# First two key chunks interleaved over the tiles of x, behind twenty full-height products of two values

## The chip, the cores and the metric

The kernel runs on one core of a Trainium2 chip. The metric is the device time in microseconds of one execution. It is a single program in which five engines run instruction streams of their own and meet at semaphores: TensorE (PE, with its weight loads shown as PEld), VectorE (DVE), ScalarE (ACT), GpSimd (POOL) and SyncE (SP, which here only issues DMAs).

## The reference, cut to what matters

Two layers of a decoder run over 512 prompt positions and 8 single-token samples, 520 columns in all, with a model width of 1024. Layer 0 mixes with an mLSTM memory, layer 1 with windowed attention; each has a gated ConvFFN and a per-layer embedding term. The change touches only the very start, the first projection of layer 0:

```
def rmsnorm(x, g):
    xf = x.astype(jnp.float32)
    y = xf * lax.rsqrt(jnp.mean(xf * xf, axis=-1, keepdims=True) + EPS)
    return (y * g.astype(jnp.float32)).astype(x.dtype)

ap = rmsnorm(hp, g_pre_mix[i])
...
proj = xn @ w_in          # q, k, v, o and eight gate columns (4 input, 4 forget)
```

## The kernel before, in words

The activations stand transposed in SBUF, as eight tiles `h[:, k, :]` (k from 0 to 7) of 128 model rows by 520 columns. Weights come in chunks: one chunk is the 1024 x 128 slice of a weight matrix that makes 128 output rows, laid out as eight blocks of 128 x 128, one for each tile of x (512 KB). The stage "kv" has twelve chunks; every later stage follows the same pattern.

Products keep near-float32 accuracy by a split. ScalarE copies a weight chunk to a rounded type (`wH`, type F32R) in `high`, VectorE makes the remainder (`wL`) in `low`; x gets the same (`xH`, times the norm's gain, and `xL`). `product` (lines 1152 to 1156) then issues six matmuls for one chunk and one tile: high by high, high by low, low by high, each for two halves of 260 columns. A chunk is 48 matmuls. All of these have F32R operands, and each stands in the profile as one MATMUL. Where the operands are of type F32, one call in the kernel stands as two MATMULs.

The norm's factor is applied after the product. So the products start on unnormalised x, and TensorE also sums the squares (line 1287: sixteen calls, F32, in four column groups of 32; then line 1295: two full F32 calls against ones). ScalarE takes the root (L816), VectorE the reciprocal (L1849), and only then the finished chunks are read out of PSUM. The gate columns are separate small F32 matmuls (`gate_parts`, L1230: `wg`, 32 columns, against `h`, two calls for each tile), collected with L1303 after the root.

The order on TensorE at the start is written out by hand: twelve matmuls on zeros (L1267: `kst`, 72 partitions, F32R, 260 columns), which wait for a memset on POOL (L622); the gate parts of tiles 0 and 1; chunk 0's `first_pair` (tiles 0 and 1, L1242 to L1254), tiles 2 to 7 of chunk 0; then chunk 1 (tiles 0 to 3), the squares, the gate parts of tiles 2 to 7, chunk 1 again (tiles 4 and 5), the full sum of squares, chunk 1 (tiles 6 and 7), tile 0 of chunk 2, the gate rows, the rest of chunk 2, and the chunks 3 to 11.

The DMAs that feed this are on two queues. SyncE's: x tile 0, tile 1, tile 2, the second half of chunk 0, tiles 3 and 4, tiles 5 to 7, chunk 1 whole, chunk 2, the constants, and then chunk 3, which waits until chunk 0 is done, as they share a slot of the ring of three (the raw weights lie where `wL` of the same slot is made). ScalarE's: the gains, then the first half of chunk 0. POOL holds its own first DMAs back until chunk 1 is in.

The tile `cring` (two blocks of 128 x 1024, type F32) is filled by POOL only after chunks 2 and 3 are done (L631) and is idle before that.

Of the kernel before, what the change touches and what calls it, by code (L numbers as in the profile page):

```python
# [5 lines left out]
F32 = mybir.dt.float32  # L6
# [7 lines left out]
P = 128  # L14
D = 1024
KT = D // P
# [34 lines left out]
CHUNK0, SLOT, USED, BEFORE = {}, {}, {}, {}  # L51
NRING, NEXTRA = 3, 5
FIRST, BESIDE = 7, 5
LASTQ = COUNT["qkv"] - 1
# [79 lines left out]
def build(nc, g):  # L134
    with ExitStack() as ctx:
# [19 lines left out]
        def sem(name):  # L155
            return ctx.enter_context(nc.semaphore(name))
# [94 lines left out]
        cring = ml("cring", [P, 2, NH, DV])  # L251
        cfin = ml("cfin", [P, NH, DV + 1])
        state = [cv[:, 0:DV + 1], cv[:, DV + 1:2 * (DV + 1)], state2[:]]
        ytok = [at(f"ytok{i}", [P, NB, DV], xL_at + (4 + 2 * i) * T * 4) for i in range(2)]
# [75 lines left out]
        s_psum, s_psumr = sem("pre_squares_by_group"), sem("pre_squares_by_group_read")  # L330
        s_raw0, s_high0, s_low0 = sem("first_weights_in"), sem("first_weights_high"), sem("first_weights_low")
        s_mm, s_read = sem("chunk_done"), sem("tile_read")
# [8 lines left out]
        s_silu, s_gated, s_hh, s_hid = sem("silu_done"), sem("gated"), sem("hid_high"), sem("hid_ready")  # L341
        s_x_rest = sem("x_rest_in")
        s_zero, s_stok, s_st_t = sem("stacks_zero"), sem("num_rows"), sem("num_turned")
# [129 lines left out]

        first_weights, front_in = g.weights["kv"][0, :, 0:KT // 2 * P], g.front

        @block.sync
        def _(sp):
            sp.dma_start(h[:, 0, :], g.x[:, 0, :]).then_inc(s_x, 16)
            sp.dma_start(h[:, 1, :], g.x[:, 1, :]).then_inc(s_x_tile[0], 16)
            sp.dma_start(h[:, 2, :], g.x[:, 2, :]).then_inc(s_x_tile[1], 16)  # L480
            sp.dma_start(raw[0][:, KT // 2 * P:KT * P], g.weights["kv"][0, :, KT // 2 * P:KT * P]).then_inc(s_raw[0], 16)
            sp.dma_start(h[:, 3:5, :], g.x[:, 3:5, :]).then_inc(s_x_mid, 16)
            sp.dma_start(h[:, 5:KT, :], g.x[:, 5:KT, :]).then_inc(s_x_rest, 16)
            sp.dma_start(raw[1][:, 0:KT * P], g.weights["kv"][1]).then_inc(s_raw[1], 16)

# [132 lines left out]
        @block.gpsimd  # L618
        def _(pool):
            nc.gpsimd.memset(wg[:], 0.0).then_inc(s_wg0, 1)  # L620
            nc.gpsimd.memset(eps[:], EPS).then_inc(s_eps, 1)
            nc.gpsimd.memset(kst[:].bitcast(F32), 0.0).then_inc(s_zero, 1)  # L622
            nc.gpsimd.memset(vst3[:].bitcast(F32), 0.0).then_inc(s_zero, 1)
            nc.gpsimd.memset(vtok[:, :, :, DV:DV + 1], 1.0).then_inc(s_zero, 1)
            pool.wait_ge(s_raw[1], 16)
            pool.dma_start(gbias[0:GATE2 + NH, :], g.gate_bias).then_inc(s_gb, 16)
# [99 lines left out]
        def _(act):  # L726
            chain = Chain(act, s_act)

            def high(stage, k):

                c = CHUNK0[stage] + k
                j, n = SLOT[c], depth(c) * P
                act.wait_ge(s_raw[j], 16 * USED[c])
                nc.scalar.activation(wH[j][:, 0:n], raw[j][:, 0:n], ACT.Copy).then_inc(s_high, 1)  # L734
# [48 lines left out]

            def first_high(half):

                act.wait_ge(s_raw[0] if half else s_raw0, 16)
                part = slice(half * KT // 2 * P, (half + 1) * KT // 2 * P)
                nc.scalar.activation(wH[0][:, part], raw[0][:, part], ACT.Copy).then_inc(s_high if half else s_high0, 1)

            act.dma_start(front[:], front_in).then_inc(s_gain, 16)  # L790
            act.dma_start(raw[0][:, 0:KT // 2 * P], first_weights).then_inc(s_raw0, 16)
            load_sqrt()
            act.wait_ge(s_gain, 16)
            for k in range(KT):
                if k == 0:
                    act.wait_ge(s_x, 16)
                if k == 1:
                    first_high(0)
                if k in (1, 2):
                    act.wait_ge(s_x_tile[k - 1], 16)  # L800
                if k == 3:
                    first_high(1)
                    act.wait_ge(s_x_mid, 16)
                if k == 5:
# [3 lines left out]
            high("kv", 1)  # L808
            for k in range(KT // 2):
                nc.scalar.activation(squares[:, k, :], h[:, k, :], ACT.Square).then_inc(s_sq, 1)  # L810
            high("kv", 2)
            act.wait_ge(s_part, 1)
            nc.scalar.activation(gpart[:], side[:, 0, 0:HT], ACT.Copy).then_inc(s_gpart, 1)
# [333 lines left out]
        def _(pe):  # L1147
# [18 lines left out]
            def weights_ready(c):  # L1166
                pe.wait_ge(s_low, c + 1)
# [66 lines left out]
            def first_pair(c):  # L1234

                wh, wl = ([t[SLOT[c]][:, k * P:k * P + P] for k in range(2)] for t in (wH, wL))
                out = bank("kv", c)
                for k in range(2):
                    if c == 0:
                        pe.wait_ge(s_xh, k + 1)  # L1240
                    for q in range(2):
                        nc.tensor.matmul(out[:, q, 0:HT], wh[k], xH[:, k, tokens(q)], start=k == 0, stop=False)  # L1242
                for k in range(2):
                    if c == 0:
                        pe.wait_ge(s_xr, k + 1)
                    for q in range(2):
                        nc.tensor.matmul(out[:, q, 0:HT], wh[k], xL[:, k, tokens(q)], start=False, stop=False)
                    if k == 0:
                        if c == 0:
                            pe.wait_ge(s_low0, 1)  # L1250
                        else:
                            weights_ready(c)
                    for q in range(2):
                        nc.tensor.matmul(out[:, q, 0:HT], wl[k], xH[:, k, tokens(q)], start=False, stop=False)  # L1254
# [21 lines left out]
            first_chunk(0, 2, KT // 2)  # L1276
            weights_ready(0)
            first_chunk(0, KT // 2, KT)
            pe.wait_ge(s_high, 2)
            first_pair(1)  # L1280
            first_chunk(1, 2, KT // 2)
            pe.wait_ge(s_const, 16)
            pe.wait_ge(s_sq, KT)
            for q in range(2):
                for k in range(KT):
                    j = k % 4
                    nc.tensor.matmul(sums[32 * j:32 * j + 32, q, 0:HT], ones[:, 0:32], squares[:, k, tokens(q)],
                                     start=(k < 4), stop=(k >= 4), skip_group_check=True)
# [547 lines left out]
        def _(dve):  # L1836
# [74 lines left out]

            def first_low(half):

                dve.wait_ge(s_high if half else s_high0, 1)
                part = slice(half * KT // 2 * P, (half + 1) * KT // 2 * P)
                nc.vector.tensor_tensor(wL[0][:, part], raw[0][:, part], wH[0][:, part].bitcast(F32), ALU.subtract
                                        ).then_inc(s_low if half else s_low0, 1)
# [6 lines left out]
            for k in range(KT):  # L1924
                if k == 1:
                    first_low(0)
                if k == 3:
                    first_low(1)
# [4 lines left out]
            low("kv", 1)  # L1933
            for k in range(KT // 2, KT):
                nc.vector.tensor_tensor(squares[:, k, :], h[:, k, :], h[:, k, :], ALU.mult).then_inc(s_sq, 1)
# [764 lines left out]
```

## Time and profile before

| | us |
|---|---|
| median of three runs | 1324.46 |
| lowest, highest | 1324.3, 1326.61 |
| the profiled execution, whole | 1325.08 |
| its span in the trace | 1323.3 |
| PE busy in the span | 1311.9 (99%) |
| DVE, ACT, POOL busy | 852.6, 584.2, 68.4 |

The profile is of one execution; times are from the start of its span. A line such as L1152 is a line of the kernel. The busy time of PE overlaps its own next matmul, as matmuls are pipelined; the distance between the starts of two is what one costs in a row of them. The page's PEclk row shows the granted TensorE clock in tenths of full speed.

### The profile page before, as it was taken

What the parts mean: (1) busy time and instruction counts of PE and PEld (TensorE: products, weight loads), DVE (VectorE), ACT (ScalarE), POOL (GpSimd) and SP (SyncE); (2) the same over time, 40 slices, a digit from 0 to 9 for tenths busy, and PEclk for the clock granted to TensorE, in tenths of its full rate; (3) what the DMA queues carried; (4) which work ended last, traced back from release to release, by engine and by line L of the source; (5) the groups of instructions that cost most, each with busy time, mean ns of one, the idle gap of its engine ahead of it and who ended that gap; (6) DMA issues with size and microseconds to landing.
All of it is one profiled execution on the core that took longest, in us unless ns stands there. A gap on an engine that the chain in (4) does not pass through costs nothing.

```text
span 1323.3 us, 25563 instructions
## 1 busy us (share of the span) xinstructions
PE 1311.9 (99%) x10976; PEld 1273.1 (96%) x10976; DVE 852.6 (64%) x1541; ACT 584.2 (44%) x1035; POOL 68.4 (5%) x107
## 2 busy tenths in 40 slices
PE   9999999999999999999999999999999999999998
PEld 8999989999999999999999977999999999999998
DVE  6437675787777775222887778688777777422385
ACT  5222345654444443222755767554444344222371
POOL 1110222000000000000012002000000000000000
PEclk9999999999999999999999999999999999999999
DMA  4543732212332233222414213212322333322231
GB/s 167 174 107 94 241 112 67 94 56 89 96 96 88 90 97 133 88 88 82 144 35 159 80 57 95 90 63 66 96 85 92 97 96 89 130 88 88 77 128 66
DMA packets 34802, 131.66 MB, mean 99 GB/s; under 512 B 4196, under 2 KB 4780, under 8 KB 34400
## 3 DMA queue, kind: packets, MB, share of 16 engines
q1 hardware_dynamic: 29376, 111.59, 26.6%
q0 software_dynamic: 5024, 18.05, 4.5%
q8 instruction: 87, 1.43, 0.5%
q10 hardware_dynamic: 288, 0.37, 0.1%
q14 instruction: 27, 0.22, 0.0%
HBM read 121.08 MB, written 10.05 MB: 99 GB/s over the span
## 4 chain that ended last, share of the span: by engine, by line
PE 95%; DVE 3%; ACT 1%; issue 0%; DMA 0%; SPq 0%; DVEq 0%; ACTq 0%
PE tile L1152 24%; PE tile L1154 24%; PE tile L1156 24%; PE tile L1162 4%; PE tile L1163 4%; PE tile L1164 4%; PE side L1162 1%; PE side L1163 1%; PE side L1164 1%; PE tile L1666 1%; PE sums L1201 1%; DVE wL L1844 0%; PE side L1320 0%; DMA h<-in_x 0%; PE sums L1717 0%
## 5 line engine op out<-in xcount | busy, mean ns | idle before, releaser
L734 ACT ACTIVATE wH<-raw 128x1024 fp32r<-128x1024 f32 (+1 forms) x191 | 211.9, 1112 | 385.6 <-DMA raw<-in_w_up 149.5
L1152 PE MATMUL tile<-xH,wH 128*128 128x260 f32 x1800 | 365.1, 284 | 0.1
L1156 PE MATMUL tile<-xH,wL 128*128 128x260 f32 x1800 | 363.0, 283 | 0.0
L1154 PE MATMUL tile<-xL,wH 128*128 128x260 f32 x1800 | 362.6, 283 | 0.0
L1844 DVE TENSOR_TENSOR wL<-raw,wH 128x1024 fp32r<-128x1024 f32 (+1 forms) x191 | 248.0, 1299 | 152.0 <-ACT wH L734 147.7
L1152 PEld LDWEIGHTS tile<-xH,wH 128*128 128x128 f32 x1800 | 277.9, 189 | 3.7 <-DVE kvq L1884 2.6
L1156 PEld LDWEIGHTS tile<-xH,wL 128*128 128x128 f32 x1800 | 277.9, 189 | 0.0
L1154 PEld LDWEIGHTS tile<-xL,wH 128*128 128x128 f32 x1800 | 277.2, 189 | 0.0
L1884 DVE SCALAR_TENSOR_TENSOR u<-tile,rstd 128x520 f32<-128x520 f32 x96 | 67.1, 699 | 123.2 <-PE tile L1156 123.2
L1152 PE MATMUL tile<-hidH,wH 128*128 128x260 f32 x616 | 124.3, 283 | 0.0
L1156 PE MATMUL tile<-hidH,wL 128*128 128x260 f32 x616 | 123.8, 282 | 0.0
L1154 PE MATMUL tile<-hidL,wH 128*128 128x260 f32 x616 | 123.8, 282 | 0.0
L1162 PE MATMUL tile<-xH,wH 128*128 128x260 f32 x400 | 116.6, 291 | 0.1
L1163 PE MATMUL tile<-xL,wH 128*128 128x260 f32 x400 | 113.1, 283 | 0.0
L1164 PE MATMUL tile<-xH,wL 128*128 128x260 f32 x400 | 112.9, 282 | 0.0
L1154 PEld LDWEIGHTS tile<-hidL,wH 128*128 128x128 f32 x616 | 95.1, 188 | 0.0
L1156 PEld LDWEIGHTS tile<-hidH,wL 128*128 128x128 f32 x616 | 94.9, 188 | 0.0
L1152 PEld LDWEIGHTS tile<-hidH,wH 128*128 128x128 f32 x616 | 94.8, 188 | 0.0
L1162 PEld LDWEIGHTS tile<-xH,wH 128*128 128x128 f32 x400 | 75.3, 188 | 3.6 <-issue 3.1
L1163 PEld LDWEIGHTS tile<-xL,wH 128*128 128x128 f32 x400 | 75.3, 188 | 0.4
L1164 PEld LDWEIGHTS tile<-xH,wL 128*128 128x128 f32 x400 | 75.3, 188 | 0.0
L953 ACT ACTIVATE cv<-u,taps 128x520 f32<-128x520 f32 x44 | 36.1, 821 | 46.4 <-DVE u L1884 46.0
(460 smaller groups left out, 1897.1 us busy)
## 6 DMA issues: line engine op xcount, KB each, us to landing
raw<-in_w_up SPq DMA_DIRECT2D x88, 512.0 KB, 3.6
raw<-in_w_down SPq DMA_DIRECT2D x32, 704.0 KB, 4.0
raw<-in_w_ple SPq DMA_DIRECT2D x16, 512.0 KB, 6.0
raw<-in_w_qo SPq DMA_DIRECT2D x12, 512.0 KB, 3.7
raw<-in_w_qkv SPq DMA_DIRECT2D x12, 512.0 KB, 3.6
raw<-in_w_kv SPq DMA_DIRECT2D x11, 512.0 KB, 3.6
cring<-in_c_in POOLq DMA_DIRECT2D x8, 512.0 KB, 4.5
out_c_s<-cring POOLq DMA_DIRECT2D x8, 512.0 KB, 4.3
```

Of the source, the lines that this page charges most:

```text
L734: nc.scalar.activation(wH[j][:, 0:n], raw[j][:, 0:n], ACT.Copy).then_inc(s_high, 1)
L953: nc.scalar.activation(dst[:], u[:, r, 2:], ACT.Identity, bias=taps[:, r, 3:4], scale=taps[:, r, 2:3]).then_inc(s_ca, 1)
L1152: nc.tensor.matmul(out[:, q, 0:HT], wh, x[0][:, k, tokens(q)], start=first, stop=False)
L1154: nc.tensor.matmul(out[:, q, 0:HT], wh, x[1][:, k, tokens(q)], start=False, stop=False)
L1156: mm = nc.tensor.matmul(out[:, q, 0:HT], wl, x[0][:, k, tokens(q)], start=False, stop=last)
L1162: nc.tensor.matmul(out, wh, x[0][:, k, tokens(q)], start=first, stop=False)
L1163: nc.tensor.matmul(out, wh, x[1][:, k, tokens(q)], start=False, stop=False)
L1164: return nc.tensor.matmul(out, wl, x[0][:, k, tokens(q)], start=False, stop=last)
L1201: mm = nc.tensor.matmul(sums[32 * j:32 * j + 32, q, 0:HT], ones[:, 0:32], square(stage, q, 4 * part + j), start=(part == 0), stop=(part == ...
L1666: nc.tensor.matmul(banks[half][:, e, at0 + 2 * HD - HD * m + k0:at0 + 3 * HD], queries[r, gp, m * P:m * P + P], qk[r, gp // 2, k0:HD * m + ...
L1844: nc.vector.tensor_tensor(wL[j][:, 0:n], raw[j][:, 0:n], wH[j][:, 0:n].bitcast(F32), ALU.subtract).then_inc(s_low, 1)
L1884: nc.vector.scalar_tensor_tensor(out=halves(dst), in0=bank(stage, c)[0:rows, :, 0:HT], scalar=scale, in1=halves(rstd[0:rows, :]), op0=ALU. ...
```

## The change

It does these things, all in the first 25 us or so of the program:

1. In place of twelve matmuls on zeros of 72 partitions, twenty calls on `spin`, a view of 388 columns of `cring` with all 128 partitions, in which the even columns hold 1.7182818 and the odd ones -0.6931472. Two memsets on POOL, now the first of its stream, write it. `spin` has the type of `cring`, F32.
2. The gate parts of tiles 0 and 1 move from ahead of the first pair to the other gate parts, behind the squares.
3. Chunk 1 is worked beside chunk 0: pair 0, pair 1, and then for every tile from 2 to 7 first chunk 0, then chunk 1. Behind them come the squares, all gate parts, the full sum of squares, and tile 0 of chunk 2. Nothing of chunk 1 is left between these any more.
4. The weights of chunk 1 come and are split in two halves as chunk 0's are. The DMA order is now: x tile 0, tile 1, tiles 2 and 3 in one, the second halves of chunks 0 and 1, tiles 4 and 5, tiles 6 and 7; the first halves of both chunks on ScalarE's queue. ScalarE and VectorE split in the same order.
5. ScalarE squares five tiles and VectorE three (four and four before). The semaphore of the group sums now counts twice: VectorE copies the sums once the squares are in, and ScalarE copies the gate parts once those are in. POOL's first DMAs wait for the last tiles of x.

```
+            for i, value in enumerate((1.7182818, -0.6931472)):
+                nc.gpsimd.memset(spin.rearrange("p (c i) -> p c i", i=2)[:, :, i], value).then_inc(s_spin, 1)
...
-            pe.wait_ge(s_zero, 1)
-            for _ in range(12):
-                nc.tensor.matmul(side[:, 1, 0:HT], kst[:, 0, :], kst[:].rearrange("r n m -> r (n m)")[:, 0:HT],
-                                 start=True, stop=True)
-            pe.wait_ge(s_wg, 1)
-            pe.wait_ge(s_x, 16)
-            gate_parts(0)
-            pe.wait_ge(s_x_tile[0], 16)
-            gate_parts(1)
-            pe.wait_ge(s_high0, 1)
+            pe.wait_ge(s_spin, 2)
+            for _ in range(20):
+                nc.tensor.matmul(side[:, 1, 0:HT], spin[:, HT:HT + P], spin[:, 0:HT], start=True, stop=True)
             first_pair(0)
-            first_chunk(0, 2, KT // 2)
-            weights_ready(0)
-            first_chunk(0, KT // 2, KT)
-            pe.wait_ge(s_high, 2)
             first_pair(1)
-            first_chunk(1, 2, KT // 2)
+            for k in range(2, KT):
+                for c in range(2):
+                    if k == KT // 2:
+                        weights_ready(c)
+                    first_chunk(c, k, k + 1)
             pe.wait_ge(s_const, 16)
             pe.wait_ge(s_sq, KT)
...
-            for k in range(2, KT):
+            mm.then_inc(s_part, 1)
+            pe.wait_ge(s_wg, 1)
+            for k in range(KT):
                 mm = gate_parts(k)
             mm.then_inc(s_part, 1)
-            first_chunk(1, KT // 2, 6)
             pe.wait_ge(s_partr, 1)
             for q in range(2):
                 mm = nc.tensor.matmul(sums[:, q, 0:HT], ones, acc[:, tokens(q)], start=True, stop=True)
             mm.then_inc(s_squ, KT)
-            first_chunk(1, 6, KT)
             weights_ready(2)
```

## Rows read from the trace of the kernel before

**Rows 1.** The page: span, busy time by engine, granted clock in 40 slices, chain, a DMA issue.
```profile
span 1323.3 us, 25563 instructions
PE 1311.9 (99%) x10976; PEld 1273.1 (96%) x10976; DVE 852.6 (64%) x1541; ACT 584.2 (44%) x1035; POOL 68.4 (5%) x107
...
PEclk9999999999999999999999999999999999999999
...
PE 95%; DVE 3%; ACT 1%; issue 0%; DMA 0%; SPq 0%; DVEq 0%; ACTq 0%
...
raw<-in_w_kv SPq DMA_DIRECT2D x11, 512.0 KB, 3.6
```

**Rows 2.** Timeline, all engines, 0 to 7 us: start, duration, engine, line, operation.
```profile
0.72 0.31 POOL L620 MEMSET wg<- 128x256 f32 x1 [0.29 <-POOLq L2676]
...
1.01 0.52 POOL L622 MEMSET kst<- 72x512 f32 x1
...
1.58 2.97 PE L1267 MATMUL side<-kst 72*128 72x260 f32 x12 [1.58 <-POOL kst L622]
...
5.77 1.08 PE L1230 MATMUL side<-h,wg 128*32 128x260 f32 x4 [0.21 <-DMA h<-in_x]
6.11 0.63 ACT L788 ACTIVATE wH<-raw 128x512 fp32r<-128x512 f32 x1 [1.32 <-DMA raw<-in_w_kv]
...
6.79 1.42 PE L1242 MATMUL tile<-xH,wH 128*128 128x260 f32 x4
```

**Rows 3.** Timeline of PE, 11 to 13 us.
```profile
11.48 0.64 PE L1154 MATMUL tile<-xL,wH 128*128 128x260 f32 x2
11.91 0.48 PE L1156 MATMUL tile<-xH,wL 128*128 128x260 f32 x2
12.23 0.40 PE L1152 MATMUL tile<-xH,wH 128*128 128x260 f32 x2
12.47 0.41 PE L1154 MATMUL tile<-xL,wH 128*128 128x260 f32 x2
```

**Rows 4.** Two stretches of 4.8 us: busy time (x matmuls touched), then granted clock, DMA.
```profile
7.00:11.80 4.80, 4.80 (x22) 4.68 (x23) 4.24 (x7) 4.00 (x7) 0.00 (x0) 1.00 1.02 417
12.10:16.90 4.80, 4.80 (x43) 4.80 (x42) 4.71 (x8) 4.53 (x7) 1.77 (x3) 1.00 0.49 152
```

**Rows 5.** Chain of waits, 0 to 30 us: start, length on the chain, piece.
```profile
18.16 1.89 PE sums L1287 x32
20.05 1.31 PE side L1230 x24
21.36 0.43 PE tile L1152 x2
...
23.00 0.88 PE sums L1295 x4
26.01 1.00 PE sums L1303 x4
```

**Rows 6.** Timeline of ACT, 20 to 31 us.
```profile
21.43 0.39 ACT L813 ACTIVATE gpart<-side 128x260 f32<-128x260 f32 x1 [4.80 <-PE side L1230]
21.71 1.05 ACT L734 ACTIVATE wH<-raw 128x1024 fp32r<-128x1024 f32 x1
23.91 0.69 ACT L816 ACTIVATE rstd<-sums,eps 128x520 f32<-128x520 f32 x1 [1.14 <-PE sums L1295]
```

**Rows 7.** Timeline, all engines, from 10 to 31 us: last x tiles, squares, reciprocal, gate rows.
```profile
10.65 1.97 ACT L806 ACTIVATE xH<-h,front 128x520 fp32r<-128x520 f32 x3 [0.56 <-DMA h<-in_x]
11.41 2.10 DVE L1930 SCALAR_TENSOR_TENSOR xL<-h,front,xH 128x520 fp32r<-128x520 f32 x3 [0.48 <-ACT xH L806]
...
14.75 2.53 DVE L1935 TENSOR_TENSOR kvq<-h 128x520 f32<-128x520 f32 x4
...
24.64 3.40 DVE L1849 RECIPROCAL rstd<-rstd 128x520 f32<-128x520 f32 x1 [0.61 <-ACT rstd L816]
28.08 0.69 DVE L1945 SCALAR_TENSOR_TENSOR cg<-sums,rstd 36x520 f32<-36x520 f32 x1
```

**Rows 8.** PE's waits over the whole span: total us, times, longest.
```profile
PE sums L1717 <- ACT softT_early L1098: 1.2, 1, 1.2
PE side L1694 <- DVE soft_late L2484: 1.0, 2, 0.5
```

More of the change, by code:

```diff
@@ L52 @@
 NRING, NEXTRA = 3, 5
+SQA = 5
 FIRST, BESIDE = 7, 5
@@ L252, in build @@
         cfin = ml("cfin", [P, NH, DV + 1])
+        spin = cring[:, 0].rearrange("p n e -> p (n e)")[:, 0:HT + P]
         state = [cv[:, 0:DV + 1], cv[:, DV + 1:2 * (DV + 1)], state2[:]]
@@ L330, in build @@
         s_psum, s_psumr = sem("pre_squares_by_group"), sem("pre_squares_by_group_read")
-        s_raw0, s_high0, s_low0 = sem("first_weights_in"), sem("first_weights_high"), sem("first_weights_low")
+        s_raw0 = [sem(f"first_weights_in{c}") for c in range(2)]
+        s_high0, s_low0 = sem("first_weights_high"), sem("first_weights_low")
         s_mm, s_read = sem("chunk_done"), sem("tile_read")
@@ L472, in unit_bank @@
             return tile[n // 2][:, n % 2, 0:HT]
-        first_weights, front_in = g.weights["kv"][0, :, 0:KT // 2 * P], g.front
+        HALF = KT // 2 * P
+        first_weights, front_in = [g.weights["kv"][c, :, 0:HALF] for c in range(2)], g.front
         @block.sync
@@ L479, in _ @@
             sp.dma_start(h[:, 1, :], g.x[:, 1, :]).then_inc(s_x_tile[0], 16)
[L480 to L484, printed above, removed]
+            sp.dma_start(h[:, 2:4, :], g.x[:, 2:4, :]).then_inc(s_x_tile[1], 16)
+            for c in range(2):
+                sp.dma_start(raw[c][:, HALF:2 * HALF], g.weights["kv"][c, :, HALF:2 * HALF]).then_inc(s_raw[c], 16)
+            sp.dma_start(h[:, 4:6, :], g.x[:, 4:6, :]).then_inc(s_x_mid, 16)
+            sp.dma_start(h[:, 6:KT, :], g.x[:, 6:KT, :]).then_inc(s_x_rest, 16)
             def load(stage, k):
@@ L782, in y_unit, with first_high @@
                 nc.scalar.activation(sq[:, k % 2, tokens(q)], src, ACT.Square).then_inc(s_yr, 1)
[L784 to L788, printed above, removed]
+            def first_high(c, half):
+                act.wait_ge(s_raw[c] if half else s_raw0[c], 16)
+                part = slice(half * HALF, (half + 1) * HALF)
+                nc.scalar.activation(wH[c][:, part], raw[c][:, part], ACT.Copy).then_inc(s_high if half else s_high0, 1)
             act.dma_start(front[:], front_in).then_inc(s_gain, 16)
-            act.dma_start(raw[0][:, 0:KT // 2 * P], first_weights).then_inc(s_raw0, 16)
+            for c in range(2):
+                act.dma_start(raw[c][:, 0:HALF], first_weights[c]).then_inc(s_raw0[c], 16)
             load_sqrt()
@@ L796, in _ @@
                     act.wait_ge(s_x, 16)
-                if k == 1:
-                    first_high(0)
                 if k in (1, 2):
+                    first_high(k - 1, 0)
                     act.wait_ge(s_x_tile[k - 1], 16)
-                if k == 3:
-                    first_high(1)
+                if k == 4:
+                    first_high(0, 1)
+                    first_high(1, 1)
                     act.wait_ge(s_x_mid, 16)
-                if k == 5:
+                if k == 6:
                     act.wait_ge(s_x_rest, 16)
@@ L807, in _ @@
                                      scale=gains[:, 0, G_PRE_MIX, k:k + 1]).then_inc(s_xh, 1)
-            high("kv", 1)
-            for k in range(KT // 2):
+            for k in range(SQA):
                 nc.scalar.activation(squares[:, k, :], h[:, k, :], ACT.Square).then_inc(s_sq, 1)
             high("kv", 2)
-            act.wait_ge(s_part, 1)
+            act.wait_ge(s_part, 2)
             nc.scalar.activation(gpart[:], side[:, 0, 0:HT], ACT.Copy).then_inc(s_gpart, 1)
@@ L1263, in first_chunk @@
                     mm.then_inc(s_mm, 1)
-            pe.wait_ge(s_zero, 1)
-            for _ in range(12):
-                nc.tensor.matmul(side[:, 1, 0:HT], kst[:, 0, :], kst[:].rearrange("r n m -> r (n m)")[:, 0:HT],
-                                 start=True, stop=True)
-            pe.wait_ge(s_wg, 1)
-            pe.wait_ge(s_x, 16)
-            gate_parts(0)
-            pe.wait_ge(s_x_tile[0], 16)
-            gate_parts(1)
-            pe.wait_ge(s_high0, 1)
+            pe.wait_ge(s_spin, 2)
+            for _ in range(20):
+                nc.tensor.matmul(side[:, 1, 0:HT], spin[:, HT:HT + P], spin[:, 0:HT], start=True, stop=True)
             first_pair(0)
-            first_chunk(0, 2, KT // 2)
-            weights_ready(0)
-            first_chunk(0, KT // 2, KT)
-            pe.wait_ge(s_high, 2)
             first_pair(1)
-            first_chunk(1, 2, KT // 2)
+            for k in range(2, KT):
+                for c in range(2):
+                    if k == KT // 2:
+                        weights_ready(c)
+                    first_chunk(c, k, k + 1)
             pe.wait_ge(s_const, 16)
@@ L1286, in _ @@
                     j = k % 4
-                    nc.tensor.matmul(sums[32 * j:32 * j + 32, q, 0:HT], ones[:, 0:32], squares[:, k, tokens(q)],
-                                     start=(k < 4), stop=(k >= 4), skip_group_check=True)
-            for k in range(2, KT):
+                    mm = nc.tensor.matmul(sums[32 * j:32 * j + 32, q, 0:HT], ones[:, 0:32], squares[:, k, tokens(q)],
+                                          start=(k < 4), stop=(k >= 4), skip_group_check=True)
+            mm.then_inc(s_part, 1)
+            pe.wait_ge(s_wg, 1)
+            for k in range(KT):
                 mm = gate_parts(k)
             mm.then_inc(s_part, 1)
-            first_chunk(1, KT // 2, 6)
             pe.wait_ge(s_partr, 1)
@@ L1909, in clear_acc, with first_low @@
                 nc.vector.memset(acc[:], 0.0).then_inc(s_acc, 1)
[L1912 to L1916, printed above, removed]
+            def first_low(c, half):
+                dve.wait_ge(s_high if half else s_high0, c + 1)
+                part = slice(half * HALF, (half + 1) * HALF)
+                nc.vector.tensor_tensor(wL[c][:, part], raw[c][:, part], wH[c][:, part].bitcast(F32), ALU.subtract
                                         ).then_inc(s_low if half else s_low0, 1)
@@ L1924, in _ @@
             for k in range(KT):
[L1925 to L1928, printed above, removed]
+                if k in (1, 2):
+                    first_low(k - 1, 0)
+                if k == 4:
+                    first_low(0, 1)
+                    first_low(1, 1)
                 dve.wait_ge(s_xh, k + 1)
@@ L1932, in _ @@
                                                ).then_inc(s_xr, 1)
-            low("kv", 1)
-            for k in range(KT // 2, KT):
+            for k in range(SQA, KT):
                 nc.vector.tensor_tensor(squares[:, k, :], h[:, k, :], h[:, k, :], ALU.mult).then_inc(s_sq, 1)
```

10 lines of the change are left out of this document (4 added, 6 removed).

## The prediction

> **What bounds the kernel now.** I read the page first. TensorE is busy 1311.9 of 1323.3 us and makes up 95% of the chain that ended last [rows 1]. Its own waits over the whole span are small: the longest single ones after the start are 1.2 us and two that make 1.0 us [rows 8]. So the kernel is a line of matmuls, and whatever is added to TensorE's line at the start, or taken from it, comes out at the end nearly one for one. The question is only what TensorE does in its first 26 us or so. For that I read the timeline of the first microseconds, the matmul spacing around 12 us, and the chain of waits up to the gate rows.
>
> Three things stand there. First, a start that nothing can use: twelve matmuls on zeros from 1.58 us, gate parts, and the first real product at 6.79 us, released by the weight split that ends at 6.74 (6.11 + 0.63) [rows 2]. Second, a slow stretch. From 6.79 us on TensorE runs without a pause, but up to 11.91 a pair of products takes 0.43 us (11.48 to 11.91), and from 12.23 on 0.24 us (12.23 to 12.47) [rows 3]. 260 columns in 0.216 us are the lower level of 1.2 GHz, and 0.120 us stand near the 2.4 GHz level. The two equal stretches say the same: 22 matmuls touched in 4.80 us, then 43 [rows 4]. The granted-clock column says 1.00 in both, and the page's clock row shows nothing of it [rows 1, 4], so here I go by the spacing. The rise is at about 12.0 us. Third, the tail of the start: squares, gates, full sum, root, gate rows at 26.01 us [rows 5].
>
> I take the start of the gate rows' matmuls (L1303, 26.01 us) as the mark. Before it stand, in both kernels, the same 96 products of chunks 0 and 1, all squares, all gate parts, the full sum and tile 0 of chunk 2. What follows it is the same in both. So the change of the time is the shift of this mark.
>
> **The spin products.** This is the step that decides. The old ones are of type F32R and cost one MATMUL for each call: 12 in the trace for 12 calls [rows 2]. The new ones read `cring`, which is F32. For F32 operands one call stands as two MATMULs: the full sum of squares (L1295) is two calls and four MATMULs of full height and width, 0.88 us on the chain at the fast clock, so 0.22 us for each, or 0.44 us a call [rows 5]. An F32R product of the same shape takes 0.120 us, so an F32 MATMUL streams its columns about twice, and a call four times. At the slow clock no full F32 call is shown. The nearest are the four gate parts at 5.77 us: two calls side by side in two column groups, and the next product starts 1.02 us later [rows 2], of which my estimate gives 4 x 0.216 = 0.87 to the streaming. I take 0.87 us for a slow call; below it the price can't go under the fast 0.44, and 1.02 is the upper bound.
>
> Start: the two memsets have 194 columns each. wg's 256 columns took 0.31 us [rows 2], so 0.24 each; from 0.72 that is 1.2, and TensorE starts at about 1.3 us (0.05 us behind a memset, as 1.53 to 1.58 before).
>
> How many are slow depends on when the clock rises. Before, it rose 5.2 us after the start of unbroken full-array products (6.79 to 12.0), and 10.4 us after the first MATMUL of all. I take the 5.2 us, as the new products fill the array and follow each other without a pause: rise at 6.5 us. Up to there 5.2 / 0.87 = 6 calls, and the other 14 take 14 x 0.44 = 6.1 us. **The spin ends at 12.6 us.** The first real products need weights at 6.7 us and so could have started at 6.8: they are now held 5.8 us by products whose result nobody reads. With the fast clock from the first one the spin would end at 1.3 + 8.8 = 10.1; wholly slow it would end at 1.3 + 17.4 = 18.7.
>
> A rule of the Trainium skill bears on the point (TensorE: Matmul & The Clock Gate, "What's actually happening"): the gate is released by how busy the engine has been, and values have no part in it; only the peak-current limiter, with three or more busy cores of a die, is called data-dependent there. By that rule the exchange of zeros for two values would buy nothing by itself. Rows of this trace can't tell: the zeros ran from 1.58 to 4.5 us and the clock had not risen by 11.9, but small gate matmuls and a pause came between [rows 2, 3]. What it would mean here is the second rival.
>
> **The two chunks side by side.** Waiting this long, TensorE finds its inputs ready. At 12.6 us, tiles 0 to 5 of x are split or in work (before, the last three ran 10.65 to 12.62 on ScalarE and 11.41 to 13.51 on VectorE [rows 7]); the added half splits of chunk 1 (2 x 0.63) come into their line in place of one of 1.05 us behind it, which shifts the last tile by about 1.3 us, to some 14.8. TensorE needs tile 7 only at 12.6 + 84 x 0.12 = 22.7. The moved DMAs carry the same bytes, and at 417 GB/s between 7 and 11.8 us [rows 4] they are in by about 12 us in either order. So the order of the DMAs, the half splits and the interleaving cost nothing and bring nothing: their cover is the spin. Without that cover (a short spin) they would set the pace at the start, and the interleaving would earn its keep there. 96 products at 0.120 are 11.5 us: from 12.6 to **24.1 us**. All of them are fast now; before, some 24 ran at 0.216, so 24 x 0.096 = 2.3 us are won here, and they are in this number.
>
> **Squares, gates, sum.** Squares: 1.89 us [rows 5]; they are ready long before (5 on ScalarE, 3 of some 0.63 us on VectorE [rows 7], done by 18 us). Gate parts: 24 MATMULs took 1.31 us, 32 take 1.75 [rows 5]. That makes 24.1 + 1.89 + 1.75 = 27.7 us. VectorE's copy of the sums (0.7 us) lies beside the gate parts, so the wait for it is gone, and the full sum takes 0.88: 28.6. Tile 0 of chunk 2 takes 0.72: 29.3.
>
> Then TensorE waits for the root, and this wait is larger than before. ScalarE's order is gate copy, split of chunk 3, root: 0.07 us after the gate parts the copy starts, 0.28 later the split, which takes 1.05, then the root with 0.69 [rows 6]. From 27.7 that ends at 27.7 + 0.07 + 0.28 + 1.05 + 0.69 = 29.8; TensorE is there at 29.3. Before, twelve products of chunk 1 and six of chunk 2 lay over the root. The price is 0.5 us. Chunk 3's weights must be in for this: their DMA is released with the end of chunk 0 (23.4) and takes 3.6 us in the median of such issues [rows 1], up to 4.5 with chunk 4's beside it (my allowance), so they land close before the split starts at 28.1. If they are late by one, the root and TensorE are late by that.
>
> **The sum.** The mark comes at 29.9 us in place of 26.0: **+3.9 us**. In pieces: products begin 5.8 us later, 2.3 us come back through the fast clock, the moved gate parts cost 0.4 more behind than they do now, the root's wait 0.5; the rest, some 0.5, is saved in pauses between matmul groups. Behind the mark: the reciprocal (3.40) and the gate rows (0.69) follow the root [rows 7], so they end about 4.4 us behind the mark, and chunk 3 needs them 5.0 + 1.0 us behind it (42 products and the gate rows). This still fits, by over 1 us. Against the profiled execution (1325.08, span 1323.3) this gives 1329.0; the median of the runs is 0.6 below that execution, so I predict 1328.5 us.
>
> **The rivals.**
>
> *The spin is cheap.* If one call were one pass, as the F32R zeros are (12 MATMULs for 12 calls [rows 2]), twenty would take 4.3 us even slow and end at 5.6, ahead of the weights. Then products start at 6.8 with the fast clock granted, held by the splits by some 0.5 us; the mark comes at 6.8 + 0.5 + 11.5 + 3.6 + 2.1 = 24.5, which is 1.5 us earlier: 1323.0. It decides at a spin that ends before 6.8 + about 2 us. For it speaks only that the count of twenty would suit such a price. Against it speaks that every F32 call in these rows stands as two MATMULs with 0.22 us each. Chance 0.10. With the clock unmoved it would be near +0.8 us.
>
> *The values don't matter and the clock rises late.* If it rises as before, 10.4 us after the first MATMUL, at 11.7 us, then 12 calls are slow and 8 fast: the spin ends at 15.2, the mark is at 32.5, +6.5 us, 1331.0. If it never rises in the spin: 18.7 us, +10, 1334.5. For it: the zeros brought no visible rise. Against: 72 of 128 rows, a pause and narrow gate matmuls explain that as well. Chance 0.10.
>
> *The clock rises almost at once.* The spin ends at 10.1 to 11, the mark moves by +1.4 to +2.3: 1326 to 1326.8. Chance 0.10.
>
> *Something of the start isn't covered*, as the DMA of chunk 3 or a wait at the gate rows: 1 to 2 us on top, within the range below.
>
> **How the numbers follow.** A measurement of this kernel tells about 0.2% (2.65 us) from no change. My forecast (rise 3.5 to 7 us behind the spin's start, mark +3 to +5) has 0.70 and lies wholly beyond that bound, with the late clock's 0.10 beside it, so slower is 0.79. The cheap spin and the early clock lie within 0.2%: same 0.18. For faster by over 2.65 us I have no mechanism: 0.03. The range goes from 1325.8 (the clock fast from the first call, +1.4) to 1331.6 (the late rise and a little more), and leaves out the cheap spin and the spin that is slow throughout.
>
> **What would show it.** In the changed kernel's timeline the spin line should have 40 MATMULs, not 20, spaced 0.43 us and then 0.22, and end near 12.6 us. `first_pair` should start right behind it with all pairs 0.24 us apart and no wait for x; the squares near 24, gate rows near 30, with an idle 0.5 us ahead of them that names the root. I am wrong if the spin has 20 MATMULs, or if it ends before 9 us; if the mark is at 30 and the time is not longer, then slack that I don't see lies further back.

## The result, and the profile after

The changed kernel takes **1329.19 us** in the median of seven runs (1328.7 to 1329.54), against 1324.64 (1324.3 to 1326.61) for the kernel before in seven runs. The ratio is 1.0031 with a 95% interval of 1.0021 to 1.0041: slower, by 4.5 us between the medians and by 4.1 us by the ratio. The forecast was 1328.5.

The profiled execution took 1329.19 us with a span of 1327.4, against 1325.08 and 1323.3. The page of the changed kernel, as in [rows 1] (busy time of each engine, share of the span, number of instructions):

```profile
span 1327.4 us, 25623 instructions
...
PE 1316.2 (99%) x11004; PEld 1277.3 (96%) x11004; DVE 851.5 (64%) x1541; ACT 585.0 (44%) x1037; POOL 69.0 (5%) x109
```

TensorE is busy 4.3 us longer and the span is 4.1 us longer. It has 28 matmuls more: 12 left, 40 came. So the spin's 20 calls are 40 MATMULs. The start in the timeline of the changed kernel (start, duration, engine, line), to be read beside [rows 2] and [rows 7]:

```profile
0.72 0.47 POOL L625 MEMSET cring<- 128x194 f32 x2 [0.29 <-POOLq L2673]
...
1.25 11.58 PE L1271 MATMUL side<-cring 128*128 128x260 f32 x40 [1.25 <-POOL cring L625]
...
5.81 0.63 ACT L794 ACTIVATE wH<-raw 128x512 fp32r<-128x512 f32 x1 [0.91 <-DMA raw<-in_w_kv]
...
8.21 0.63 ACT L794 ACTIVATE wH<-raw 128x512 fp32r<-128x512 f32 x1 [1.16 <-DMA raw<-in_w_kv]
...
12.48 0.83 PE L1249 MATMUL tile<-xH,wH 128*128 128x260 f32 x4
```

The first weights are split at 6.44 us, and TensorE touches them at 12.48. What was at 6.79 [rows 2] is 5.7 us later, and no row between says that anything else was missing: the only releaser in 11 us is POOL's memset at the start. Two stretches of 4.8 us inside the spin, with the columns of [rows 4]:

```profile
1.30:6.10 4.80, 4.80 (x11) 3.82 (x12) 0.99 (x2) 2.50 (x4) 1.59 (x5) 1.00 0.90 274
6.90:11.70 4.80, 4.80 (x24) 4.16 (x23) 3.78 (x7) 3.65 (x8) 0.00 (x0) 1.00 1.04 415
```

Eleven or so MATMULs in 4.8 us are 0.44 us each, 24 (two of them touched only at an end) are 0.21 to 0.22. These are about twice the 0.216 and 0.120 us of an F32R product of the same 260 columns, at either level of the clock. Two stretches of 0.8 us (same columns) show where the level changes:

```profile
5.60:6.40 0.80, 0.80 (x3) 0.61 (x3) 0.09 (x1) 0.59 (x2) 0.00 (x0) 1.00 0.98 373
6.40:7.20 0.80, 0.80 (x5) 0.68 (x5) 0.73 (x2) 0.66 (x2) 0.00 (x0) 1.00 1.05 405
```

Read one by one in the timeline, the MATMULs start 0.43 to 0.44 us apart up to the one at 6.18, the next starts at 6.53, and from there they are 0.22 us apart. So the clock rose during the one from 6.18, at about 6.4 us (worked out from its 0.35 us). The rises of the other kernels below are read in the same way.

The chain of waits of the changed kernel, to be read beside [rows 5], has the rest of the start:

```profile
24.30 1.89 PE sums L1284 x32
26.19 1.80 PE side L1236 x32
28.01 0.39 ACT gpart L819
28.40 0.94 ACT wH L740
29.34 0.59 ACT rstd L822
29.98 1.07 PE sums L1300 x4
```

The gate rows start at 29.98 us in place of 26.01. Later in the program nothing is regained or added. The squares of the up stages (first and last start, in us, behind the three durations) in the kernel before and in the changed one:

```profile
L1201 PE MATMUL sums<-squares_up,const x64: 382/383/407, 244.6 to 887.7; 128*32 128x260 f32 x64
L1207 PE MATMUL sums<-squares_up,const x64: 382/383/407, 248.6 to 891.8; 128*32 128x260 f32 x64
```

They stand 4.0 and 4.1 us later, and the span ends 4.1 us later. A shift of 4.0 us at 30 us is the whole result.

### The profile page after: what moved, and what is told of

It is laid out like the page before. It is cut to its first block, busy times and chain, and to the rows that moved or that the text cites. A ratio compares the mean times of both kernels' runs of the same rounds, so it can differ in the third digit from the quotient of the medians.

```text
span 1327.4 us, 25623 instructions
## 1 busy us (share of the span) xinstructions
PE 1316.2 (99%) x11004; PEld 1277.3 (96%) x11004; DVE 851.5 (64%) x1541; ACT 585.0 (44%) x1037; POOL 69.0 (5%) x109
## 4 chain that ended last, share of the span: by engine, by line
PE 95%; DVE 3%; ACT 2%; issue 0%; POOL 0%; DVEq 0%; ACTq 0%; POOLq 0%
PE tile L1158 24%; PE tile L1162 23%; PE tile L1160 23%; PE tile L1168 4%; PE tile L1169 4%; PE tile L1170 4%; PE side L1271 1%; PE side L1168 1%; PE side L1169 1%; PE side L1170 1%; PE tile L1663 1%; PE sums L1207 1%; DVE wL L1841 0%; PE side L1317 0%; ACT wH L740 0%
```

## The experiments

"Mark" is the start of the gate rows' matmuls, as in the prediction. It is given as the timeline has it. The chain, from which the prediction took its 26.01, has the same start, but 0.07 us later in the three kernels of the old order, where this start overlaps the matmul ahead of it. A name with a_ is the changed kernel with the named edit, one with b_ the kernel before with it. Each kernel was compared with the kernel before on the same chip. Some kernels, the one before among them, scatter by 2 us from run to run; the last section says what was seen of it.

| kernel | spin | median us | ratio to before, 95% | mark | span |
|---|---|---|---|---|---|
| before | 12 F32R, zeros, 72 high | 1324.64 | | 25.94 | 1323.3 |
| changed | 20 F32, two values | 1329.19 | 1.0031 (1.0021 to 1.0041) | 29.98 | 1327.4 |
| a_f30 | 30 F32 | 1333.96 | 1.0067 (1.0052 to 1.0082) | 33.83 | 1332.5 |
| a_f6 | 6 F32 | 1324.32 | 0.9999 (0.9989 to 1.0008) | 25.14 | 1322.4 |
| a_r24 | 24 F32R | 1325.08 | 1.0003 (0.9994 to 1.0012) | 24.86 | 1322.6 |
| b_f20 | old order, 20 F32 | 1329.23 | 1.0034 (1.0021 to 1.0047) | 30.02 | 1327.4 |
| b_r24 | old order, 24 F32R | 1325.16 | 1.0003 (0.9995 to 1.0012) | 25.48 | 1323.4 |
| a_zeros12 | new order, old spin | 1326.91 | 1.0010 (1.0001 to 1.0018) | 25.75 | 1323.0 |
| a_zeros24 | 24 F32R, zeros, 72 high | 1325.92 | 1.0010 (1.0000 to 1.0020) | 25.86 | 1323.8 |
| a_f20_zero | 20 F32, zeros | 1329.28 | 1.0032 (1.0020 to 1.0045) | 30.48 | 1327.8 |
| a_r24_zero | 24 F32R, zeros | 1326.08 | 1.0005 (0.9996 to 1.0014) | 25.02 | 1324.8 |
| a_r24_72 | 24 F32R, two values, 72 high | 1326.17 | 1.0013 (1.0004 to 1.0022) | 26.25 | 1325.6 |
| a_root | changed, root first | 1328.97 | 1.0029 (1.0018 to 1.0040) | 28.83 | 1327.5 |
| a_f6_root | 6 F32, root first | 1324.40 | 0.9996 (0.9987 to 1.0005) | 24.87 | 1322.4 |

### Is it the length of the spin?

The dose was changed both ways, in the changed kernel:

```
-            for _ in range(20):
+            for _ in range(30):        # a_f30;  range(6): a_f6
```

> The changed kernel with thirty F32 calls instead of twenty. Theory (every call past the first weights' arrival goes into the time whole, four passes each): 10 x 0.44 = 4.4 us more than the changed kernel, 1333.6 us. Rival (part of the 4.5 us comes from something else than the spin's length, as the new order): less than 3 us more.

> The changed kernel with six F32 calls instead of twenty. Theory (only the length counts): 12 MATMULs of 0.433 us end at 6.5 us, just under the arrival of the first weights, so the other 14 calls were all loss: 1325.0 us, as with 24 F32R calls, mark near 25. Rival (six are too few to bring the clock): products at 0.43 us a pair till 9 to 12 us, 1326 to 1327.

Ten calls more made it 4.8 us longer (1333.96 against 1329.19), ten times 0.44 us and a little. The spin in the timeline of a_f30, and its mark in the chain:

```profile
1.25 15.45 PE L1271 MATMUL side<-cring 128*128 128x260 f32 x60 [1.25 <-POOL cring L625]
...
33.83 1.07 PE sums L1300 x4
```

In the traces the mark is 3.9 us later. The clock rose at 5.4 us in a_f30, 1.0 us earlier than in the changed kernel, which takes 0.5 off the 4.4. Some 1.2 us of its span come from the fall of the clock told in the last section. Fourteen fewer made it 4.9 us shorter and brought it back to the kernel before (1324.32 against 1324.54, measured beside it). The short spin in the timeline of a_f6:

```profile
1.25 4.73 PE L1271 MATMUL side<-cring 128*128 128x260 f32 x12 [1.25 <-POOL cring L625]
7.11 1.13 PE L1249 MATMUL tile<-xH,wH 128*128 128x260 f32 x4 [1.13 <-ACT wH L794]
8.08 0.40 PE L1254 MATMUL tile<-xL,wH 128*128 128x260 f32 x2
8.32 0.40 PE L1258 MATMUL tile<-xH,wL 128*128 128x260 f32 x2
```

The spin now ends before the weights are there; the wait names ScalarE's split (1.13 us), not the spin. The pairs behind it are 0.24 us apart: six calls were enough for the clock, which rose at 5.0 us in this execution. So 14 of the 20 calls brought nothing here.

### Is it the price of F32?

The same two values, in the same place, declared F32R, so that a call is one MATMUL:

```
+        spin_r_tile = at("spin", [P, HT + P], ml.top, F32R)   # at cring's address
...
-            for _ in range(20):
-                nc.tensor.matmul(side[:, 1, 0:HT], spin[:, HT:HT + P], spin[:, 0:HT], start=True, stop=True)
+            for _ in range(24):
+                nc.tensor.matmul(side[:, 1, 0:HT], spin_r[:, HT:HT + P], spin_r[:, 0:HT], start=True, stop=True)
```

> The changed kernel with the spin as 24 calls on F32R data of the same two values (one MATMUL a call), instead of 20 F32 calls. My theory (the length of the spin is the whole loss, and its price is the two MATMULs of about two passes each that F32 takes): 24 x 0.217 = 5.2 us, the spin ends at 6.5 us, products start at 6.6, pair 1 waits for its weights until about 8.9, mark (gate rows) at 25.0, so about 5.0 us below the changed kernel: 1324.2 us. Rival (the interleaved order is itself slower or supply of x stalls it): spin short, but mark at 26.5 or later and time 1325.8 or more. Rival (F32R products do not bring the clock): products 0.43 us a pair until 12 us, time 1326.5.

The timeline of a_r24:

```profile
1.25 4.54 PE L1273 MATMUL side<-spin 128*128 128x260 f32 x24 [1.25 <-POOL spin L626]
6.70 1.13 PE L1250 MATMUL tile<-xH,wH 128*128 128x260 f32 x4 [0.90 <-ACT wH L795]
...
8.87 0.74 PE L1250 MATMUL tile<-xH,wH 128*128 128x260 f32 x4
```

Twenty-four calls take 4.54 us where twenty took 11.58. Here the clock rose at 4.4 us, during the spin; in b_r24 below all 24 calls are slow and take 5.57. The mark comes at 24.86, 5.1 us ahead of the changed kernel, as expected, and the median is 1325.08; the expected 1324.2 was 0.9 too low. In span a_r24 is 0.7 us below the kernel before, but the medians of the runs don't tell the two apart (ratio 1.0003, 0.9994 to 1.0012).

### Is the interleaving worth anything?

Four kernels answer this: the old order under either spin, and the new order with the old spin.

```
# b_f20: the kernel before, with the two memsets and this in place of the zeros
+            pe.wait_ge(s_spin, 2)
+            for _ in range(20):
+                nc.tensor.matmul(side[:, 1, 0:HT], spin[:, HT:HT + P], spin[:, 0:HT], start=True, stop=True)
# b_r24: the same with the 24 F32R calls
# a_zeros12: the changed kernel, with the twelve calls on kst
```

> The kernel before with nothing changed but its spin, which becomes the changed kernel's (two memsets, twenty F32 calls on the two values). Theory (under so long a spin the interleaving, the DMA order and the split halves are worth nothing, and only the order at the root differs): spin ends at 12.5 us, mark near 29.5 to 30.0, time within 0.6 us of the changed kernel, 1328.7 to 1329.3. Rival (the new order costs time of its own, the spin less): 1327.5 or less.

> The kernel before with its twelve zero products replaced by 24 F32R calls of full height on the two values; order and DMAs as before. Theory: clock high from about 6.5 us, real products in the old order start at 7.3, chunk 0 is then held by the supply of x (last tile split at 13.5) and ends at 14.2 instead of 15.1, so about 0.8 us below before: 1323.8 us. Rival (a fast clock is worth all 24 slow products): 2.3 us below before, 1322.3. Rival (no earlier rise): 1324.6 to 1325.

> The changed kernel with the old spin (twelve F32R calls on zeros of 72 partitions); the interleaving, the DMA order and the moved gate parts stay. Theory: products start at 6.8 us at 0.43 us a pair until the clock rises near 12 us, none of them waits for x; squares near 20.7, mark near 26.6, time 3.4 below the changed kernel and 0.6 above before: 1325.6 us. Rival (interleaving costs by itself): 1327 or more.

The spin and the mark in the timeline of b_f20:

```profile
1.25 11.61 PE L1271 MATMUL side<-cring 128*128 128x260 f32 x40 [1.25 <-POOL cring L623]
...
30.02 1.07 PE L1306 MATMUL sums<-gpart,front 128*36 128x260 f32 x4
```

Under the long spin the new order is worth nothing: b_f20 has the same span (1327.4) and within 0.1 us the same mark and median as the changed kernel. The clock rose at nearly the same time in the two profiled executions (6.5 and 6.4 us), so the marks can be compared. The whole loss is in the spin, shown by doing that part alone.

Under the short spin the order shows. PE in b_r24:

```profile
9.32 0.40 PE L1161 MATMUL tile<-xH,wL 128*128 128x260 f32 x2
10.47 0.51 PE L1157 MATMUL tile<-xH,wH 128*128 128x260 f32 x2 [0.75 <-DVE xL L1935]
...
12.38 0.51 PE L1157 MATMUL tile<-xH,wH 128*128 128x260 f32 x2 [0.19 <-DVE xL L1935]
```

With a fast clock and one chunk, TensorE overtakes the tiles of x and waits twice for their split, as expected. With two chunks side by side (a_r24) it does not; it waits for chunk 1's first half instead, to 8.87 us. The mark is 24.86 against 25.48, 0.6 us earlier, and the span 0.8 us shorter: that is what the new order earns, in one trace of each. The two kernels differ in the whole of the new order (interleaving, DMAs, half splits, gate parts, squares), and its parts were not run one by one. The medians (1325.08 and 1325.16) don't tell it. b_r24 was expected to end chunk 0 at 14.2 us and to take 1323.8; chunk 0 ended at 14.6, and the median is 1.4 us above the forecast.

a_zeros12 was forecast at 1325.6 and its median is 1326.91, but its eleven runs fall in two groups, five from 1324.8 to 1326.2 and six from 1326.9 to 1327.2. Its profiled execution is the fastest of them (1324.79). In it the clock rose at 10.4 us and not near 12, and the mark came at 25.75 and not at 26.6. The profile therefore speaks for the low group alone. I leave the median unexplained, and it doesn't exclude the rival (that the interleaving costs time when nothing covers it).

### Do the values matter, or the height?

Three changes of the spin alone, with the doubled old spin beside them:

```
-            for i, value in enumerate((1.7182818, -0.6931472)):
+            for i, value in enumerate((0.0, 0.0)):                       # a_f20_zero, a_r24_zero
-                nc.tensor.matmul(side[:, 1, 0:HT], spin_r[:, HT:HT + P], spin_r[:, 0:HT], ...)
+                nc.tensor.matmul(side[:, 1, 0:HT], spin_r[0:72, HT:HT + P], spin_r[0:72, 0:HT], ...)   # a_r24_72
-            for _ in range(12):
+            for _ in range(24):                                          # a_zeros24, on kst
```

> The changed kernel with both memset values set to 0.0, all else the same, so 20 full-height F32 calls on zeros. If values play no part in the clock's rise: rise near 6.2 us after the span's start, spin ends near 12.5 us, 1329.2 us. If zeros do not count: the spin stays at 0.43 us a MATMUL and ends at 18.6 us, time 1335 us or more.

> 24 F32R calls of full height on zeros. If values play no part, the clock rises 3 to 7 us after the first and the first real products are at 0.24 us a pair; 1325.1 us. If zeros in one-pass calls count less, the rise comes at 9 to 12 us and the time is 1326 to 1327.

> The changed kernel with the old spin doubled: 24 F32R calls on zeros of 72 partitions, 2.0 to 7.2 us if slow, without a pause before the products. If neither values nor height matter, only unbroken work: the clock rises between 5 and 8 us, and the time is that of the 24 full-height calls, 1325.1 us. If 72 of 128 partitions count less: the rise stays near 10 to 12 us, 1326 to 1327.5 us.

> 24 F32R calls on the two values, but over 72 of the 128 partitions. If height matters (as the doubled old spin suggests, whose clock rose at 10 us): slow pairs until 9 to 12 us, 1326 us. If height plays no part and that run was a matter of when its spin fell: rise 3 to 7 us after the first, 1325.1 us.

The values don't matter in these runs. With zeros in all 128 partitions the changed kernel takes 1329.28 us. The start of its timeline:

```profile
1.25 12.09 PE L1271 MATMUL side<-cring 128*128 128x260 f32 x40 [1.25 <-POOL cring L625]
12.99 0.83 PE L1249 MATMUL tile<-xH,wH 128*128 128x260 f32 x4
```

The clock rose at 7.5 us: the MATMULs start 0.43 us apart up to there, and 0.22 behind it. In a_r24_zero the first full-height products, at 6.90 us, are already fast:

```profile
6.90 1.13 PE L1250 MATMUL tile<-xH,wH 128*128 128x260 f32 x4
7.86 0.40 PE L1255 MATMUL tile<-xL,wH 128*128 128x260 f32 x2
8.10 0.40 PE L1259 MATMUL tile<-xH,wL 128*128 128x260 f32 x2
```

The height does, in the four executions seen. PE in a_r24_72, with the same two values as a_r24 but 72 rows of them:

```profile
1.25 5.57 PE L1273 MATMUL side<-spin 72*128 72x260 f32 x24 [1.25 <-POOL spin L626]
6.64 1.42 PE L1250 MATMUL tile<-xH,wH 128*128 128x260 f32 x4
...
10.89 0.60 PE L1259 MATMUL tile<-xH,wL 128*128 128x260 f32 x2
11.32 0.41 PE L1255 MATMUL tile<-xL,wH 128*128 128x260 f32 x2
11.57 0.40 PE L1259 MATMUL tile<-xH,wL 128*128 128x260 f32 x2
```

The spin stays slow, and so do the first products: a pair takes 0.43 us up to 11.32 and 0.25 from there. With 24 zeros of 72 rows, a_zeros24, the rise comes at 10.0 us, though TensorE had not paused since 1.99:

```profile
1.99 5.57 PE L1271 MATMUL side<-kst 72*128 72x260 f32 x24 [1.99 <-POOL kst L628]
7.36 1.07 PE L1249 MATMUL tile<-xH,wH 128*128 128x260 f32 x4
```

In the kernel before it was about 12.1 [rows 3], in a_zeros12 10.4. Counted from the first product over the full array, the rise came 5.3 us later in the kernel before, 3.9 in a_zeros12, 2.6 in a_zeros24 and 4.7 in a_r24_72. Counted from the first matmul of any height, these four 72-row kernels needed 8.0 to 10.5 us (two of them with a pause behind the twelve calls), and the ten with a full-height spin 3.2 to 6.2 us. The ranges don't meet, also without the two with a pause, so 72 rows count for less. That they count for nothing is not shown, as the 2.6 us of a_zeros24 lie below the shortest full-height wait.

### Can the wait for the root be taken away?

```
             nc.scalar.activation(gpart[:], side[:, 0, 0:HT], ACT.Copy).then_inc(s_gpart, 1)
-            high("kv", 3)
             act.wait_ge(s_squ, KT)
             nc.scalar.activation(halves(rstd[:]), sums[:, :, 0:HT], ACT.Sqrt, ...).then_inc(s_root, 1)
+            high("kv", 3)
```

> The changed kernel with ScalarE's split of chunk 3 behind the root instead of ahead of it. Theory (TensorE waits for the root because this split of 1.05 us stands ahead of it): the root ends about 0.5 us sooner and the gate rows start at about 29.5 instead of 29.98, so 0.3 to 0.5 us off: 1328.8 us. Rival (the root waits for the sums in any case): no shift of the mark, 1329.2.

> The changed kernel with six F32 calls and the root ahead of the split of chunk 3: both remedies together. Theory: mark at 24.6, 1.4 ahead of the kernel before, time 1323.9 us, 0.4 below the six calls alone. Rival (what is won at the mark is lost behind it, as the split of chunk 3 and with it VectorE's line to the reciprocal come later): 1324.3 or more.

In part. The first real product, the root and the mark in the timeline of a_root (PE, ACT, PE):

```profile
11.51 0.83 PE L1249 MATMUL tile<-xH,wH 128*128 128x260 f32 x4
...
28.08 0.70 ACT L821 ACTIVATE rstd<-sums,eps 128x520 f32<-128x520 f32 x1 [0.66 <-PE sums L1293]
...
28.83 1.07 PE L1300 MATMUL sums<-gpart,front 128*36 128x260 f32 x4
```

From the first real product to the mark a_root takes 17.3 us, the changed kernel 17.5: 0.2 us are won, where 0.3 to 0.5 had been expected. The gate rows still start right behind the root's end (28.78), and the root now waits for the sums, as the rival had it; there was no more to win by this exchange. The mark itself is 1.15 us earlier than in the changed kernel, but 1.0 us of that is the clock, which rose at 4.5 us in this execution and so ended the spin sooner. And the gain is lost behind the mark. VectorE's lines of the two kernels, the changed one first:

```profile
29.38 1.23 DVE L1841 TENSOR_TENSOR wL<-raw,wH 128x1024 fp32r<-128x1024 f32 x1 [2.42 <-ACT wH L740]
30.52 3.40 DVE L1846 RECIPROCAL rstd<-rstd 128x520 f32<-128x520 f32 x1
```

```profile
29.75 1.23 DVE L1841 TENSOR_TENSOR wL<-raw,wH 128x1024 fp32r<-128x1024 f32 x1 [3.77 <-ACT wH L740]
30.90 3.40 DVE L1846 RECIPROCAL rstd<-rstd 128x520 f32<-128x520 f32 x1
34.33 0.69 DVE L1942 SCALAR_TENSOR_TENSOR cg<-sums,rstd 36x520 f32<-36x520 f32 x1
```

The split of chunk 3 now comes later, VectorE makes its remainder ahead of the reciprocal, and so the reciprocal starts 2.1 us behind the mark in place of 0.5. VectorE has read the gate rows at 35.02 us, TensorE's next product into `sums` starts at 35.07, and the pair ahead of it took 0.35 us in place of 0.24; the changed kernel has no such gap. The first squares of the up stage stand 218.6 us behind the mark in the changed kernel and 218.9 in a_root (247.7 less 28.83). Nothing is left of the 0.2 us. My theory for both kernels missed; the rival of a_f6_root (won at the mark, lost behind it) came nearer, with 1324.40 us against 1324.32 for a_f6, measured at another time. No version was measured to beat the kernel before: the best, a_f6 and a_f6_root, are at ratios of 0.9999 and 0.9996 with 1 inside both intervals.

## Why the prediction was right, by its own steps

**The bound.** TensorE's line decides, one for one: confirmed. The mark moved by 4.0 us, and the squares of the up stages and the end of the span by 4.0 to 4.1.

**The start of the spin.** 1.3 us forecast, 1.25 measured; the two memsets take 0.47.

**The price of a call.** Two MATMULs for a call, 0.44 us fast and 0.87 slow: confirmed by the count (40) and by 0.22 and 0.44 us for one MATMUL. The slow price, which no row of before showed, came out at the value that was taken from the column count, and under the bound of 1.02.

**The rise of the clock.** 6.5 us forecast, 6.4 read. I had counted the 5.2 us from the first unbroken full-array product and not the 10.4 from the first matmul, and the runs on height say that this was the better start to count from. That the value came out to 0.1 us was luck: with full-height spins the clock rose 3.2 to 6.2 us after their start, which moves the end of a spin of 20 by 1.5 us (11.51 in a_root, 12.99 in a_f20_zero).

**The end of the spin, and the interleaving.** 12.6 forecast, 12.48 measured. The two chunks then ran without a wait, as forecast, but took 11.8 us and not 11.5 (the squares start at 24.23 in the timeline, 24.1 forecast); and b_f20 shows that order, DMAs and half splits were worth nothing under this cover. That the interleaving would earn something without it was said, and b_r24 against a_r24 gives the size for the new order as a whole: 0.6 us at the mark.

**The tail.** The squares took 1.89 us as forecast, the gate parts 1.80 for 1.75. Here one term was mis-sized, the wait for the root: 0.5 us forecast, 0.25 in the trace, since the term ahead of it was too small. I gave tile 0 of chunk 2 0.72 us behind the full sum; its first pair took 0.44 us (28.66 to 29.10) and the whole tile ended near 29.6 and not at 29.3, while the root came at 29.93 for 29.8. Both errors lie ahead of the same wait, so the mark hardly felt them: 29.98 us against 29.9.

**The sum in pieces.** This second way to the +3.9 us has a remainder that no row gave: "some 0.5" for pauses between matmul groups. Of the measured 4.0 us, 5.7 are the later start, 2.3 come back through the fast clock, 0.45 are the moved gate parts and 0.25 the wait for the root. That leaves 0.1 us saved in pauses. The forecast of the mark didn't use the remainder, as it was added up stage by stage.

**The median.** The forecast 1328.5 is 0.7 below 1329.19. Of this 0.2 are in the span (4.1 for 3.9). The other 0.5 comes from the correction by which I went from the profiled execution to the median: 0.6 less for the kernel before, 0.0 for the changed one, whose profiled execution is its median.

**The rivals.** The cheap spin (one pass a call) falls with the 40 MATMULs. The clock didn't rise almost at once: it rose 5.2 us behind the spin's start, and the earliest of ten full-height spins, a_r24's, needed 3.2. Nothing of the start was left uncovered: chunk 3's split follows the gate copy without a pause at 28.30 us, so its weights were in.

The rival of the late rise was half right. The values have no part, with 1329.28 us for zeros and 1329.19 for values. The Trainium skill has the gate follow how busy the engine has recently been (TensorE: Matmul & The Clock Gate, "What's actually happening"), and the trace agrees in so far as zeros of full height brought the clock too. It is the peak-current limiter that it calls data-dependent ("Seeing it yourself"); that values have no part in the gate was my reading of the two together. But the late rise that I hung on it didn't follow: 24 calls on zeros of full height brought the clock (a_r24_zero) where 24 on zeros of 72 rows had not (a_zeros24). For the twelve old calls the length may count beside the height, as they last 3.0 us and the shortest wait seen was 3.2; twelve F32R calls of full height were not run.

## What to carry to other kernels

A warm-up ahead of real work costs nothing only as long as it ends before the first operands are there; work out its end in MATMULs and passes, not in calls, as an F32 call here is two MATMULs of two passes and costs 0.44 us where F32R costs 0.12. Fill all the partitions and don't care for the values. The type matters only through this price: six F32 calls did here what 24 F32R calls did. And before reordering for a faster clock, ask what is the next to be late. A fast clock from the first product on is worth 2.3 us. Of these the old order kept 0.5 at the mark, as it waited for the tiles of x (b_r24); the new one kept 1.1, as it waited for chunk 1's weights and for the root and had more gate parts ahead of the mark (a_r24). The medians don't tell these 1.1 us.

## What was not expected of the hardware

The height of the spin's operands: 24 matmuls over 72 partitions, for 5.4 us without a pause, left the clock at its lower level for another 2.6 us (a_zeros24) and 4.7 us (a_r24_72) of full-height products behind them; with 12 to 60 MATMULs over 128 partitions it rose 3.2 to 6.2 us after the first, in ten traces. No row names the cause, and no height but 72 and 128 was run.

The granted-clock column of the profile shows nothing of this at the start: it says 1.00 in the slow stretches of the spin as in the fast ones.

The clock also falls far from the change. In some executions the granted clock drops for a moment in the attention stage of layer 1, where TensorE stands idle in pieces. Stretches of a_root and of the changed kernel, with the columns of [rows 4] (the granted clock is the third number from the end):

```profile
795.00:800.00 5.00, 4.34 (x33) 3.09 (x33) 3.47 (x11) 3.22 (x14) 0.00 (x0) 0.66 0.00 0
```

```profile
795.00:800.00 5.00, 4.32 (x49) 3.33 (x50) 4.37 (x15) 4.16 (x18) 0.00 (x0) 1.00 0.00 0
```

In a_root 33 matmuls are touched in these 5 us, in the changed kernel 49. It costs 1.0 us here: a_root is 0.9 us ahead of the changed kernel at the first squares of the up stage (247.7 against 248.6), 0.1 behind it at the last (891.9 against 891.8). a_f30, a_r24_zero and a_r24_72 show a fall between 790 and 805 us too. From the first of these squares to the last they take 644.4, 644.6 and 644.6 us, the changed kernel 643.2, so it costs them 1.2 to 1.4 us. Their spans stand 1.3, 2.4 and 2.0 us higher than their marks say; the fall explains all of it in a_f30 and the larger part in the other two. What started the fall is not shown: TensorE is busy 1.14 us of the 2 us ahead of it in a_root, and 1.16 in the changed kernel, where the clock stays.

The runs of the kernel before scatter by 2 us, and their mean granted clock goes with it. Of 76 runs measured beside the experiments, the 31 with a mean of 1.000 took 1324.08 to 1325.43 us, the 8 with 0.998 took 1325.49 to 1326.12. This makes such a fall likely there too, but no profiled execution of that kernel shows one, and it stays open why the changed kernel's seven runs lie within 0.8 us.
